# Expert weights loaded in two pieces: gate and up columns apart from down columns

## The diff under test

The expert matrices come as two inputs, wgu (gate and up, rows of 8192) and wdn (down, rows of 4096), and so do the bf16 copies. A slot is filled by two indirect loads with the same row numbers. The first fills the gate and up columns; POOL issues it, after the gather of the token rows, when the up product of visit v - 4 is done. The second fills the down columns when the down product of v - 4 is done; it stands in POOL's stream behind the gate and up load of visit v + 1. On the PE the gate product waits for the first load, the down product for the second. The casts and the loads of the kept expert are each issued as two DMAs too.

```diff
-    C.wbf = nc.dram_tensor("wbf", [(NE - KEPT) * 128, EW], BF16, kind="Internal").ap()
+    C.wgu = nc.dram_tensor("wgu_bf", [(NE - KEPT) * 128, GU], BF16, kind="Internal").ap()
+    C.wdn = nc.dram_tensor("wdn_bf", [(NE - KEPT) * 128, EW - GU], BF16, kind="Internal").ap()
...
-            def load(v):
-                E.w_in[v % S].landed(e.indirect_dma_start(
-                    out=slot_cols(wall, v % S), out_offset=None, in_=wexp,
+            def load(v, ev, src, a, b):
+                ev[v % S].landed(e.indirect_dma_start(
+                    out=slot_cols(wall, v % S)[:, a:b], out_offset=None, in_=src,
                     in_offset=bass.IndirectOffsetOnAxis(ap=Q.lidx[:, v:v + 1], axis=0),
                     bounds_check=w_rows, oob_is_err=False), (layer, v))
+
+            def down_weights(v):
+                if v >= S:
+                    e.wait_ge(E.down_mm.sem, E.down_mm.at((layer, v - S + RUN - 1, 1)))
+                load(v, E.w_down, wdn, GU, EW)
...
             for v in range(nv):
                 if v >= S:
-                    e.wait_ge(E.down_mm.sem, E.down_mm.at((layer, v - S + RUN - 1, 1)))
+                    e.wait_ge(E.up_mm.sem, E.up_mm.at((layer, v - S + RUN - 1)))
...
-                if v >= EARLY:
-                    load(v)
+                load(v, E.w_gu, wgu, 0, GU)
+                if v >= 1:
+                    down_weights(v - 1)
+            down_weights(nv - 1)
...
             def gate(v):
                 weights_at(v)
                 if v == 0:
-                    e.wait_ge(E.w_kept.sem, E.w_kept.at(layer))
-                e.wait_ge(E.w_in[v % S].sem, E.w_in[v % S].at((layer, v)))
+                    e.wait_ge(E.w_kept.sem, E.w_kept.at((layer, KEPT - 1, 1)))
+                e.wait_ge(E.w_gu[v % S].sem, E.w_gu[v % S].at((layer, v)))
...
             def down(v):
+                e.wait_ge(E.w_down[v % S].sem, E.w_down[v % S].at((layer, v)))
                 e.wait_ge(E.aT_done.sem, E.aT_done.at((layer, v)))
...
-    C.M.w_cast.landed(e.dma_start(out=C.wbf[r:r + n, :], in_=C.I.wexp[1][KEPT * 128 + r:KEPT * 128 + r + n, :], max_dma_last_dim=8192), r + n)
+    rows, src = slice(r, r + n), slice(KEPT * 128 + r, KEPT * 128 + r + n)
+    C.M.w_cast.landed(e.dma_start(out=C.wgu[rows, :], in_=C.I.wgu[1][src, :], max_dma_last_dim=8192), (r + n, 0))
+    C.M.w_cast.landed(e.dma_start(out=C.wdn[rows, :], in_=C.I.wdn[1][src, :], max_dma_last_dim=8192), r + n)
```

More of the change, by code:

```diff
@@ L112, in emit_program @@
     I.rb_bc = din("rb_bc", [128, 16])
-    I.wexp = [din("wexp%d" % l, [NE * 128, EW]) for l in range(2)]
+    I.wgu = [din("wgu%d" % l, [NE * 128, GU]) for l in range(2)]
+    I.wdn = [din("wdn%d" % l, [NE * 128, EW - GU]) for l in range(2)]
     I.nrow = din("nrow", [2, D])
@@ L412, in _ @@
             for s in range(KEPT):
-                C.M.w_kept.landed(e.dma_start(out=slot_cols(C.wall[0], S + s), in_=I.wexp[0][s * 128:(s + 1) * 128, :]), 0)
+                kept_load(C, e, 0, s)
         @block.tensor
@@ L782 @@
 RING = 4
-EARLY = 0
 EW = 12288
+GU = 8192
 EARLY_CAST = 6
@@ L971, in __init__ @@
         self.w_cast = Ev(nc, "c_w_cast", K)
-        self.w_in = [Ev(nc, "c_w_in%d" % i, K) for i in range(S)]
+        self.w_gu = [Ev(nc, "c_w_gu%d" % i, K) for i in range(S)]
+        self.w_down = [Ev(nc, "c_w_down%d" % i, K) for i in range(S)]
         self.rows_in = [Ev(nc, "c_rows_in%d" % i, K) for i in range(RING)]
@@ L1032, in stage_moe @@
     Q.vv = [P.t("vv%d" % i, [128, T, 2, nv], BF16) for i in range(2)]
-    wexp = C.wbf if layer == 1 else I.wexp[layer]
+    wgu, wdn = (C.wgu, C.wdn) if layer == 1 else (I.wgu[0], I.wdn[0])
     with nc.Block() as block:
@@ L1059, in _ @@
             e.wait_ge(E.loads.sem, E.loads.at(layer))
-            for v in range(EARLY):
-                load(v)
             e.wait_ge(E.tables.sem, E.tables.at(layer))
@@ L1231, in cast_rows, with kept_load @@
 def cast_rows(C, e, r, n):
-    C.M.w_cast.landed(e.dma_start(out=C.wbf[r:r + n, :], in_=C.I.wexp[1][KEPT * 128 + r:KEPT * 128 + r + n, :], max_dma_last_dim=8192), r + n)
+    rows, src = slice(r, r + n), slice(KEPT * 128 + r, KEPT * 128 + r + n)
+    C.M.w_cast.landed(e.dma_start(out=C.wgu[rows, :], in_=C.I.wgu[1][src, :], max_dma_last_dim=8192), (r + n, 0))
+    C.M.w_cast.landed(e.dma_start(out=C.wdn[rows, :], in_=C.I.wdn[1][src, :], max_dma_last_dim=8192), r + n)
+def kept_load(C, e, layer, x):
+    slot, rows = slot_cols(C.wall[layer], S + x), slice(x * 128, (x + 1) * 128)
+    C.M.w_kept.landed(e.dma_start(out=slot[:, 0:GU], in_=C.I.wgu[layer][rows, :]), (layer, x, 0))
+    C.M.w_kept.landed(e.dma_start(out=slot[:, GU:EW], in_=C.I.wdn[layer][rows, :]), (layer, x, 1))
 def gathers(C, e, ev, yb, n, ring, t):
@@ L1652, in _ @@
             for s in range(KEPT):
-                C.M.w_kept.landed(e.dma_start(out=slot_cols(C.wall[1], S + s), in_=I.wexp[1][s * 128:(s + 1) * 128, :]), 1)
+                kept_load(C, e, 1, s)
             for i in range(16):
@@ L2029, in _prep @@
     ncol = ncol.reshape(2, 2, 8, 128).transpose(3, 1, 0, 2)
+    rows = [expert_rows(g["moe_w_gate"][l], g["moe_w_up"][l], g["moe_w_down"][l]) for l in range(2)]
     common = {
@@ L2045, in _prep @@
         "rb_bc": f(np.broadcast_to(g["router_b"][None, :], (128, 16))),
-        "wexp0": f(expert_rows(g["moe_w_gate"][0], g["moe_w_up"][0], g["moe_w_down"][0])),
-        "wexp1": f(expert_rows(g["moe_w_gate"][1], g["moe_w_up"][1], g["moe_w_down"][1])),
+        **{"wgu%d" % l: f(rows[l][:, 0:GU]) for l in range(2)},
+        **{"wdn%d" % l: f(rows[l][:, GU:EW]) for l in range(2)},
         "nrow": f(g["norm2_g"]),
```

## The program it belongs to

```python
def moe(h, w_router, b_router, w_gate, w_up, w_down):
    ...                                   # sigmoid scores, best group of 4, top 2 in it, weights w
    for e in range(N_EXPERTS):
        y = (jax.nn.silu(h @ w_gate[e]) * (h @ w_up[e])) @ w_down[e]
        out = out + gates[..., e:e + 1] * y
    return out
```

## The kernel as it stood

| what | us |
|---|---|
| median of 3 runs | 2675.39 |
| lowest, highest run | 2672.64, 2738.16 |
| profiled execution | 2677.86 |
| its span on the slowest core (core 6) | 2676.3 |
| busy on that core: PE, PEld, DVE, ACT, POOL | 1668.4, 941.5, 855.9, 826.3, 543.3 |
| DMA queues of that core, share of 16 engines' span: POOL's, SP's | 51.9%, 16.2% |

### Its profile

The page is one execution under the profiler, slowest core; times in us unless marked ns, Lnnn a source line. Parts: engine busy times, 40 slices in busy tenths (PEclk is TensorE's granted clock), DMA queues, the critical chain, the costliest instruction groups (busy, mean ns, idle before and its releaser), DMA issues. The chain is left out here.

```text
span 2676.3 us, 36172 instructions; the slowest of 8 cores (2565.0 to 2676.3 us)
## 1 busy us (share of the span) xinstructions
PE 1668.4 (62%) x10956; PEld 941.5 (35%) x11104; DVE 855.9 (32%) x1534; ACT 826.3 (31%) x1357; POOL 543.3 (20%) x500
## 2 busy tenths in 40 slices
PE   2657988888525655547806566686867447778910
PEld 2324555555212222223404454343434223334400
DVE  1103344443451111111215764131313441122248
ACT  2303444443101111111314333363535212222323
POOL 2010001110011111111246540111100022222257
PEclk9878899999757777878957777786776668889965
DMA  9895666656518678789586435999961126688778
GB/s 180 158 129 112 134 129 130 135 107 119 146 34 172 156 154 178 151 175 197 135 217 189 154 102 112 141 125 135 136 129 40 44 94 227 225 285 279 225 245 297
DMA packets 102447, 416.85 MB, mean 156 GB/s; under 512 B 22016, under 2 KB 23808, under 8 KB 96128
## 3 DMA queue, kind: packets, MB, share of 16 engines
q0 software_dynamic: 57632, 263.42, 51.9%
q1 hardware_dynamic: 44640, 151.10, 16.2%
HBM read 782.46 MB, written 142.15 MB: 345 GB/s over the span
## 5 line engine op out<-in xcount | busy, mean ns | idle before, releaser
L1108 PE MATMUL ps<-pc_wall,pcv_hTv 128*128 x1535 | 427.4, 425 | 274.5 <-DMA pc_wall<-wexp,pc_lidx 205.4
L1108 PEld LDWEIGHTS ps<-pc_wall,pcv_hTv 128*128 128x128 bf16 x1568 | 163.6, 107 | 476.5 <-issue 363.5
L1068 POOL DMA_INDIRECT pc_ring<-h2d,pc_gid x98 | 93.1, 950 | 776.8 <-PE ps L1108 674.6
L1189 ACT ACTIVATE pcv_sg<-ps 128x512 bf16<-128x512 f32 x98 | 58.5, 597 | 504.6 <-PE ps L1108 504.6
L1814 ACT ACTIVATE pe_PT<-ps 128x512 bf16<-128x512 f32 x312 | 163.7, 603 | 138.8 <-PE ps L1708 137.9
L1183 ACT ACTIVATE pcv_hTv<-ps 128x1024 bf16<-128x1024 bf16 x98 | 100.3, 1023 | 301.9 <-PE ps L1117 301.9
L1222 DVE COPY pcv_AT<-ps 128x512 bf16<-128x512 bf16 x98 | 41.6, 424 | 444.6 <-PE ps L1144 444.6
L1108 PE MATMUL ps<-pc_wall,pcv_AT 128*128 x751 | 179.1, 380 | 4.4 <-DVE pcv_AT L1222 2.6
L484 PE MATMUL ps<-pb_hTg,pb_win 128*128 128x256 bf16 x1152 | 136.7, 282 | 17.6 <-DMA pb_win<-a_w_in 10.6
L518 PE MATMUL ps<-pb_wout,pb_prodT 128*128 128x512 bf16 x558 | 133.7, 400 | 20.2 <-DVE pb_tmp L699 17.3
L487 PE MATMUL ps<-pb_win,pb_hTg 128*128 128x512 bf16 x558 | 134.0, 401 | 14.3 <-DMA pb_win<-a_w_in 12.5
(11 more groups left out here) (249 smaller groups left out, 2545.1 us busy)
## 6 DMA issues: line engine op xcount, KB each, us to landing
yd<-pcu_ysb SPq DMA_DIRECT2D x98, 512.0 KB, 7.0
wbf<-wexp POOLq DMA_DIRECT2D x9, 3072.0 KB, 89.0
pb_wa<-ada_w POOLq DMA_DIRECT2D x40, 512.0 KB, 8.2
wbf<-wexp POOLq DMA_DIRECT2D x16, 1152.0 KB, 15.4
xd<-pb_xr SPq DMA_DIRECT2D x18, 512.0 KB, 5.7
pd_xb<-xd SPq DMA_DIRECT2D x18, 512.0 KB, 4.2
pb_xin<-x SPq DMA_DIRECT2D x16, 512.0 KB, 5.0
pb_win<-a_w_in POOLq DMA_DIRECT2D x8, 1024.0 KB, 61.9
```

Source lines behind the costliest of these rows:

```text
L1068: E.rows_in[v % RING].landed(e.indirect_dma_start(out=ring[:, v % RING, :], out_offset=None, in_=C.h2d, in_offset=bass.IndirectOffsetOnAxi ...
L1108: return e.add_instruction(mybir.InstMatmult(name=nc.get_next_instruction_name(), engine=mybir.EngineType.PE, ins=[rhs, e.lower_ap(lhsT, f ...
```

## A guess before measuring

Expert stages were taken as bound by waits for weights, layer 0 above all. Core 6 would end at 2676.3 - 76 - 61 = 2539, core 3 at 2667.2 - 100 = 2567; 2560 us was taken between them, range 2505 to 2625.

## On the chip

Run time went down by 3.2%.

The changed kernel takes **2609.74 us** (median of 4 runs, 2587.92 to 2697.99) beside 2679.16 us for the kernel before on the same chip. The ratio is 0.9678, with a 95% interval of 0.9613 to 0.9744. So it is faster, by 67 to 86 us, where the forecast of 2560 us meant 115 to 119. The profiled execution took 2587.92 us, the lowest of the four and 22 us under their median; its slowest core is core 3 now, as forecast.

What follows compares the result with a forecast made beforehand.

Steps and rivals of the forecast that it cites:

- the length of the packets: Expert-stage loads: packet times taken as unchanged, 400 us in layer 0 and 254 us in layer 1 on core 6.
- core 6, layer 0: Expert stage: 400 us of DMA time at 95% busy gives 421 instead of 497 us, gain 76 us.
- core 6, layer 1: Expert stage: 254 us of DMA time over 0.92 gives 276 instead of 337 us, gain 61 us.
- core 3, layer 0: Expert stage: 458 us of DMA time over 0.95 gives 482 instead of 537 us, gain 55 us.
- core 3, layer 1: Expert stage: gain about 45 us, as it waited 47.4 us there instead of 65.4.
- The split: Transfers in smaller pieces: taken as nothing; upper bound 76 us, from 33 more real loads at 2.3 us each.
- one more POOL issue: POOL: 98 more indirect issues, hidden under visits of 5.85 us; 128 us if all were exposed.
- B: Rival: DMA rate capped near 290 GB/s, layer 0 462 us, layer 1 about 293, total 2612 us; chance 0.20.
- A: The forecast itself: expert stages take the longer of DMA and PE time; 2560 us, from 2530 to 2590; chance 0.60.
- E: Rival: y stores land slowly behind loads and hold the expert stages; slower, near 2780 us; chance 0.06.
- D: Rival: early-issued loads only queue behind those in flight, almost nothing gained; 2665 us; chance 0.06.
- C: Rival: packets get no longer and all starts fit, core 3 gains 134 us; 2530 us; chance 0.08.

Runs made afterwards that it cites:

- e2: Changed kernel with the gate and up load again waiting for the down product of visit v-4, gate product still waiting for that load alone: ratio 0.9731 to before.
- e9: Kernel before with only the split: both loads issued together after the down product of v-4, gate product waiting for both; ratio 1.0071 to before.
- e4: Kernel before with each cast to bf16 issued as two DMAs into the one tensor: 2674.27 us, ratio 0.9982.
- e5: Changed kernel with a third output buffer for the y stores, second run: 2614.12 us, ratio 0.9736 to before.
- e7: Changed kernel with both old waits back, the down load still behind the next visit's gate and up load: ratio 1.0453 to before.
- e8: Changed kernel with other router biases on cores 1, 3, 5 and 7, quieting their loads until 869 to 891 us: 2697.09 us in one run.
- e6: The changed kernel itself, run again later for comparison on the same chip: 2615.41 us, ratio 0.974 to before.
- e11: Changed kernel with other router biases on cores 4 to 7, whose real loads began only at 878 to 893 us: 2758.92 us, median of three runs.

## Afterwards

### Why the prediction was right and where it was wrong

**The mechanism was right.** The gate and up columns go out ahead of the wait that they used to follow, three visits of core 6 went from 34.1 to 28.1 us (forecast 27 or 28), and the DMA share of layer 0's loads on core 6 is 97% (forecast 95%). Core 3 became the slowest core. Layer 1's weight waits fell from 65.4 to 27.5 us (forecast: under 25). In layer 0 they fell from 205.4 to 72.5 us (forecast: near 130), but other waits took the place of some: 48.2 us for copies of DVE and ACT, held up by the stores in the example above, and 17.9 us for token rows, 138.6 us in all. The experiments bear the mechanism out as far as they go: the early issue alone brings most, the short wait nearly as much (e2), and that the edits do not add up fits a stage that takes the longer of two totals.

**The step that failed is the length of the packets.** The prediction divided layer 0's 400 us of packet time by 0.95 and left out the growth of packet times that it had itself named as possible. The share came out at 0.97, but the packet time was 434 us (97% of 448): each core now loads while its neighbour does. 434 over 0.95 would have been 457; measured is 448. In layer 1 254 us became 276 (95% of 291). Counted to the landing of the last load, layer 0 on core 6 went from 398 us of packets in 494 to 431 in 438. Of the 33 us that came, 16 are those of the weights' packets and 12 those of the token rows', whose 4096-byte packets went from 246 to 299 ns.

The gains in us, core by core; those measured are of whole stages. (Of core 6's 62 us in layer 0, 56 lie in the stretch just named.)

| term | forecast | measured |
|---|---|---|
| core 6, layer 0 | 76 | 62 |
| core 6, layer 1 | 61 | 43 |
| core 3, layer 0 | 55 | 35 |
| core 3, layer 1 | 45 | 22 |
| core 6, all else | 0 | 36 |
| core 3, all else | 0 | 24 |
| core 3, span | 100 | 81 |

The expert stages of the core that counts gave 57 us, not 100. The rest came from stages that the forecast left as they were (attention 10 us, the gap ahead of the attention layer's projections 5, the tail 7 and the projections 4 on core 3). Of these only attention's share was seen again in each such kernel; the others are of the size by which single profiles differ. Here the forecast had luck: the median of 2609.74 us lies inside its range, and 24 us more would have been 2634, outside it (2505 to 2625). One more step was loose. By its own sums core 3 ends at 2567 us and is the slowest; the time is that of the slowest core, so there was nothing to be taken between 2539 and 2567, and the forecast of 2560 should have been 2567.

**The costs taken as nothing.** The split was put at nothing between bounds of 0 and 76 us. It costs 0.7% of the whole, some 19 us (e9); 13 show in the two stages, and where the rest goes no run tells. The casts in halves do cost nothing (e4). The 1.3 us per visit of one more POOL issue lie under other work: POOL still stood idle ahead of its gather, 11.52 us in the example above.

**The rivals.** B, a rate capped at 290 GB/s, had 462 and 293 us for core 6; measured are 448 and 291, against A's 421 and 276. Its rate was closer than A's free packets (302 and 293 GB/s of layer 0 and 1), and its total of 2612 is nearer to the medians 2609.74 and 2615.41 than A's 2560. It had 0.20, and the row behind it, 290 GB/s at a DMA share of 0.86, deserved more than the argument that something else bound it there. E's store waits happened as described, up to 12.1 us each with DVE standing before line 1237 (1228 in the kernel before), but they cost nothing that the loads would not have cost (e5). D is excluded by the time, C by the packets.

### What to carry to other kernels

- Where a buffer's refill waits for the last of its readers, split it by reader and issue the larger part early. Then price the transfer anew: once both cores of a pair load without a pause, packets take longer, here by 7 to 10%.
- A busy share of the DMA near 1 is no rate. Compare the duration of a packet with that of the fastest ones of its size, with the neighbour loading.
- Before a split load's second part goes behind another visit's wait, make sure that nothing reads it early. It cost 37 and 78 us of stage time here where the gate product waited for it (e7), and nothing where only the down product did (e2).

### What the runs showed of the hardware

- A 16384-byte packet of a converting load (32768 bytes of float32 read) takes a mean of 1230 to 1289 ns while the neighbouring core loads no weights (even cores of e8 up to 868.5 us) and 1597 to 1791 ns while it loads (e6, 795 to 890 us). Quiet cores of the other die make little difference (1617 to 1715 ns on cores 0 to 3 in e11), and so does a loading core of the other pair on the die (1226 ns on core 6 while core 5 loaded).
- A load of 3 MB cut into 2 and 1 MB costs some 0.2 us per visit in layer 1 (9.1 us over 41 visits) and no more than that in layer 0 (3.9 us, within the spread of profiles), far from 2.3 us each as in an empty load's landing.
- A wait for a store on DVE reaches the PE through the order of DVE's stream: 11.34 us for the store at line 1237, 6.29 us of them at the PE.
